# Moving the cache decay, the first page loads, the convolution's norm and the last two tails in a decoder step

## The diff under test

Decay moves into heads_prepare: its page numbers and gathers are issued at that stage's start, its two big tiles lie where attention's output will be, and its arithmetic stands among that stage's. The page table and the first four quads of pages (16 pages) are loaded there too. The bias loads of attention are issued by GpSimd. conv_norm is dropped as a stage, and its steps stand in first_tokens, whose sixteen gates are now ordered all attention gates first, then all convolution gates; w_out is loaded later. The tail of tile 7 takes three ticks from the end of its values, that of the sample tile stands whole in one tick behind its last values.

```diff
 def heads_prepare(nc, sh, io, z, qkvT, qkvS, vtok, pages, att_at):
+        lfp = s.over("lf_pages", [P, NG, PAGE * H], F32, att_at)
+        run = s.over("running", [P, NG, H, PAGE], F32, att_at + 4 * NG * PAGE * H)
         @block.sync
+            for g in range(NG):
+                sp.dma_start(ptc[:, g:g + 1], ...).then_inc(e["pt_loaded"], 16)
+            pages.load_table(sp)
             sp.wait_ge(e["q_scaled"], 1)
...
+            for g in range(NG):
+                sp.wait_ge(e["excl_ready"], H * (g + 1))
+                sp.dma_start(sh.ex_s[g], run[:, g, :, :]).then_inc(e["stored"], 16)
+            pages.load_first(sp)
             sp.wait_ge(e["rows_stored"], 16 * (9 + NG * SD))
-            sp.wait_ge(e["stored"], 16 * 6)
+            sp.wait_ge(e["stored"], 16 * (6 + NG))
         @block.gpsimd
+            pool.wait_ge(e["pt_loaded"], 16 * NG)
+            for g in range(NG):
+                pool.indirect_dma_start(lfp[:, g, :], None, ...).then_inc(got[g], 16)
+            ...                                    # the mask tri, as in cache_decay
         @block.vector
...
             dve.tensor_scalar(a[:, :], cum[:, :], -1.0, None, ALU.mult).then_inc(e["ln_ready"], 2)
+            for g in range(NG):
+                dve.wait_ge(got[g], 16)
+                ...                                # 8 running sums and a copy, as in cache_decay
             for t in range(NT + 1):                # the copies of v
...
+            for g in range(NG):
                 dve.wait_ge(e["later_ready"], NG)
                 ...                                # as in cache_decay
-def cache_decay(nc, sh, io): ...

+class Pages:
+    def load_quad(self, sp, r, row, at, cache):
+        sp.load(self.regs, self.table[0:1, row, at:at + QUAD])
+        for p in range(QUAD):
+            page = sp.snap(self.regs[p], min_val=0, max_val=cache.shape[1] - 1)
+            sp.dma_start(self.ring[:, r, p, :], cache[0, ds(page, 1)]...).then_inc(self.page_in[r], 16)
+    def load_first(self, sp):
+        sp.wait_ge(self.table_loaded, 16 * (BD + 1))
+        for q in range(4):
+            self.load_quad(sp, q, 0, q * NPAGES, self.io["cache_k"])

 def attention(...):
         @block.sync
-            ...                                    # the nine loads of the table
             for hd in range(2):
                 load_head(hd)
-            sp.wait_ge(e["table_loaded"], 16 * (BD + 1))
-            for q in range(4):
-                load_step(q)
-            load_bias(0)
...
-                    if j == base[g] - 3:
-                        load_bias(g)
         @block.gpsimd
+            def load_bias(g):
+                if g:
+                    pool.wait_ge(e["pc_made"], NI * g)
+                    pool.wait_ge(e["pn_made"], g)
+                for b in range(GRP):
+                    for q in range(SD):
+                        row = GRP * q + b
+                        pool.dma_start(lg[row::GRP * SD, 0:L]..., sh.ex_s[g, ...]...).then_inc(sh.bias_loaded, 16)
+                        pool.dma_start(lg[row::GRP * SD, L:L + SD], ...).then_inc(sh.bias_loaded, 16)
...
+            for g in range(NG):
+                load_bias(g)

-def conv_norm(nc, sh, yT): ...
 def first_tokens(...):
         @block.sync
-            for k in range(KD):
-                sp.dma_start(wout[:, k, :], wo[:, k, :]).then_inc(e["wout_loaded"], 16)
...
+                if y == KD + 3:
+                    sp.wait_ge(e["yT_made"], CK)
+                    for k in range(KD):
+                        sp.dma_start(wout[:, k, :], wo[:, k, :]).then_inc(e["wout_loaded"], 16)
         @block.tensor
+            means()
             for y in range(NG2):
                 gate(y)
+                if 1 <= y <= NCH:
+                    variance(y - 1)
                 project(y)                         # project(KD) waits for yT_made
         @block.scalar
+            for c in range(NCH):
+                squares(c)
             for y in range(NG2):
+                if 2 <= y <= 1 + NCH:
+                    root_y(y - 2)
+                if y == 6:
+                    for k in range(CK):
+                        silu(k)
         @block.vector
             for y in range(NG2):
+                if 1 <= y <= NCH:
+                    invert_y(y - 1)
+                if 3 <= y <= 2 + NCH:
+                    scale_y(y - 3)
+                if y == 7:
+                    for k in range(CK):
+                        finish_y(k)

 def experts(...):
     def tail_at(t):
-        return v_end(t) + {0: 6, 1: 2}.get(t, 0) if t < NT else v_end(NT - 1) + 4
+        return v_end(t) + {0: 6, 1: 2}.get(t, 0) if t < NT else v_end(t) + 1
+    TAIL = (1, 2, 3, 4, 5, 5, 6, 7, 8)
+    def tail_step(t, x):
+        if t == NT - 1:
+            return tail_at(t) + (0, 0, 0, 1, 1, 1, 1, 1, 2)[x]
+        return tail_at(t) + (TAIL[x] if t < NT else 0)
+    SUM, NORM, TURN, GATE0, GATE1, PLE0, PLE1, ROOT2, FINISH = range(9)
-    LAST = tail_at(NT) + 9
+    LAST = tail_at(NT)
```

More of the change, by code:

```diff
@@ L416, in _, with __init__, load_table, heads_prepare @@
             dve.tensor_copy(tok[:, :], pb[1][0:NS, :]).then_inc(e["tok_copied"], 1)
-def heads_prepare(nc, sh, io, z, qkvT, qkvS, vtok):
+PAGES_AT = 191 * 1024
+class Pages:
+    def __init__(self, nc, s, io):
+        self.io = io
+        self.ring = s.over("pages", [P, 4, QUAD, AW], F32, PAGES_AT)
+        self.table = s.over("table", [1, 2, BD * NPAGES], I32, PAGES_AT - 8 * BD * NPAGES)
+        self.lowest = PAGES_AT - 8 * BD * NPAGES
+        self.table_loaded = s.sem("table_loaded")
+        self.page_in = [s.sem(f"pages_loaded{r}") for r in range(4)]
+        self.regs = None
+    def load_table(self, sp):
+        pt = self.io["page_table"]
+        sp.dma_start(self.table[:, 0, :], pt.rearrange("(a b) n -> a (b n)", a=1)).then_inc(self.table_loaded, 16)
+        for g in range(NG):
+            for b in range(GRP):
+                at = GRP * NPAGES * g + b
+                sp.dma_start(self.table[:, 1, at:at + GRP * (NPAGES - 1) + 1:GRP], pt[GRP * g + b:GRP * g + b + 1, :],
+                             allow_slow_non_contiguous=True).then_inc(self.table_loaded, 16)
+    def load_quad(self, sp, r, row, at, cache):
+        sp.load(self.regs, self.table[0:1, row, at:at + QUAD])
+        for p in range(QUAD):
+            page = sp.snap(self.regs[p], min_val=0, max_val=cache.shape[1] - 1)
+            sp.dma_start(self.ring[:, r, p, :], cache[0, ds(page, 1)].rearrange("a k h d -> k (a h d)"))\
+                .then_inc(self.page_in[r], 16)
+    def load_first(self, sp):
+        self.regs = [sp.alloc_register(f"page{p}") for p in range(QUAD)]
+        sp.wait_ge(self.table_loaded, 16 * (BD + 1))
+        for q in range(4):
+            self.load_quad(sp, q, 0, q * NPAGES, self.io["cache_k"])
+def heads_prepare(nc, sh, io, z, qkvT, qkvS, vtok, pages, att_at):
     with Scope(nc, "prep") as s:
@@ L426, in heads_prepare @@
         onesrow = s.sb("onesrow", [H, SEQ])
+        ptc = s.sb("page_of_row", [P, NG], I32)
+        lfp = s.over("lf_pages", [P, NG, PAGE * H], F32, att_at)
+        run = s.over("running", [P, NG, H, PAGE], F32, att_at + 4 * NG * PAGE * H)
+        tot = s.sb("totals", [P, NG, H])
+        later = s.sb("later", [P, NG, H])
+        tri = s.sb("tri", [P, P])
+        assert nc.sbuf_base <= pages.lowest
+        decay = s.ps("later")
         kb, vb, lb = [s.ps(f"k{i}") for i in range(2)], [s.ps(f"v{i}") for i in range(2)], s.ps("l")
         names = ("k_turned v_turned k_copied v_copied lf_turned q_scaled dve_step act_step "
-                 "z_ready exp_ready ln_ready keep_made stored rows_stored lf_copied pool_step")
+                 "z_ready exp_ready ln_ready keep_made stored rows_stored lf_copied pool_step "
+                 "pt_loaded tri_step tri_made summed later_ready excl_ready")
         e = {n: s.sem(n) for n in names.split()}
         block = s.block()
-        mx = 32
+        got = sh.lf_gathered
         @block.sync
         def _(sp):
+            for g in range(NG):
+                sp.dma_start(ptc[:, g:g + 1], io["page_table"][GRP * g:GRP * g + GRP].rearrange("b (n a) -> (b n) a", a=1))\
+                    .then_inc(e["pt_loaded"], 16)
+            pages.load_table(sp)
             sp.wait_ge(e["q_scaled"], 1)
@@ L488, in _ @@
             last.then_inc(e["lf_turned"], 1)
+            pe.wait_ge(e["tri_made"], 1)
+            pe.wait_ge(e["summed"], NG)
+            for g in range(NG):
+                pe.matmul(decay[:, g * H:(g + 1) * H], tri[:, :], tot[:, g, :], start=True, stop=True)\
+                    .then_inc(e["later_ready"], 1)
         @block.scalar
@@ L516, in _ @@
             dve.tensor_scalar(a[:, :], cum[:, :], -1.0, None, ALU.mult).then_inc(e["ln_ready"], 2)
+            for g in range(NG):
+                dve.wait_ge(got[g], 16)
+                lf3 = lfp[:, g, :].rearrange("p (k h) -> p h k", h=H)
+                for h in range(H):
```

(109 more changed lines are left out.)

128 lines of the change are left out of this document (35 added, 93 removed).

## What the kernel has to compute

```python
# every cached row's decay: the log forget values after it
lfp = cache_lf[page_table].reshape(Bd, L, H)
excl = lax.cumsum(lfp, axis=1, reverse=True) - lfp
s_past = einsum('bqhd,bkhd->bhqk', q, kp) * scale + swapaxes(excl, 1, 2)[:, :, None, :] + cnew_t[..., :, None]
# the convolution branch: layer norm over 512 channels, then silu
y = jax.nn.silu(layernorm(y + b_dw, ln_g, ln_b)) @ w_conv_proj
merged = sigmoid(ga) * att + sigmoid(gc) * conv
h = h + merged @ w_out
h = h + peer(rmsnorm(h, g_ffn), w_pq, sub_keys, exp_u, exp_v)   # 8 heads x 16 experts of each token
# the tail of each token
h = h + (p_i @ w_ple) * sigmoid(rmsnorm(h, g_ple) @ w_ple_gate)
return rmsnorm(h, g_final)
```

## The kernel as it stood

| | before |
|---|---|
| median of 3 runs, us | 4361.41 (4353.93 to 4361.58) |
| profiled execution: its time, its span, us | 4353.03, 4351.3 |
| TensorE matmul busy | 2584.5 us (59%) |
| VectorE busy | 2406.3 us (55%) |
| GpSimd busy | 2149.7 us (49%) |
| ScalarE busy | 737.2 us (17%) |
| share of the chain that ended last: DMA, GpSimd, TensorE, VectorE, issue | 26, 16, 10, 9, 9% |

### Its profile

How to read it: one execution, slowest core, us unless ns; L and a number is a source line. 1 busy time by engine, 2 the same in 40 slices (tenths; PEclk the granted TensorE clock), 3 DMA queues, 4 the chain that set the end, 5 groups by cost and what they waited for, 6 DMA issues and landing times.

```text
span 4351.3 us, 41460 instructions
## 1 busy us (share of the span) xinstructions
PE 2584.5 (59%) x12341; PEld 1280.0 (29%) x12341; DVE 2406.3 (55%) x7829; ACT 737.2 (17%) x1258; POOL 2149.7 (49%) x2210
## 2 busy tenths in 40 slices
PE   6982988977869966567743434343343343344466
PEld 5981645536645632222210101010010010010012
DVE  3012565532258976566655766666666767666301
ACT  2011634521112211011102101011010111111001
POOL 2310000004024566566766676767767767667672
PEclk9995999898989988788866656565665566656588
DMA  4106777576297999899999999999999999999993
GB/s 133 44 23 179 253 266 250 188 270 186 91 322 285 326 394 408 336 411 409 405 402 405 355 409 388 409 390 409 409 392 403 408 392 396 409 387 399 392 409 153
DMA packets 525240, 1402.88 MB, mean 322 GB/s; under 512 B 53007, under 2 KB 166344, under 8 KB 523734
## 3 DMA queue, kind: packets, MB, share of 16 engines
q0 software_dynamic: 304416, 1108.48, 64.8%
q1 hardware_dynamic: 215806, 283.16, 20.0%
q10 hardware_dynamic: 4800, 8.65, 0.5%
HBM read 1355.89 MB, written 44.63 MB: 322 GB/s over the span
## 4 chain that ended last, share of the span: by engine, by line
DMA 26%; POOL 16%; PE 10%; DVE 9%; issue 9%; SPq 1%; ACT 0%; DVEq 0%; POOLq 0%; PEldq 0%
DMA exp_U<-in_exp_u,exp_idx 12%; DMA exp_V<-in_exp_v,exp_idxT 12%; POOL exp_V L1907 8%; POOL exp_U L1890 8%; PE exp_ps_y L2033 5%; DVE exp_U L2314 5%; PE exp_ps_w L2065 2%; DVE exp_picked L2300 1%; DMA exp_U<-in_exp_v,exp_idxT 1%; PE exp_ps_w L1943 1%; POOL exp_U L1907 1%; SPq L1805 1%; PE exp_ps_w L1953 1%; DMA keys_wk<-key_weights 1%; DVE exp_si L2264 0%
## 5 line engine op out<-in xcount | busy, mean ns | idle before, releaser
L2314 DVE CUSTOM_DVE_ANT_0 exp_U<-exp_ps_x,exp_U 128x1024 f32<-128x1024 f32 x1056 | 1259.5, 1222 | 771.5 <-DMA exp_U<-in_exp_u,exp_idx 770.8
L2033 PE MATMUL exp_ps_y<-exp_V,exp_spread 128*32 128x512 f32 x3968 | 797.2, 944 | 1353.8 <-DMA exp_V<-in_exp_v,exp_idxT 1353.3
L1890 POOL DMA_INDIRECT exp_U<-in_exp_u,exp_idx x1056 | 1003.3, 950 | 520.0 <-DVE exp_dots L2314 258.1
L1907 POOL DMA_INDIRECT exp_V<-in_exp_v,exp_idxT x992 | 944.0, 952 | 496.0 <-issue 264.4
L2033 PEld LDWEIGHTS exp_ps_y<-exp_V,exp_spread 128*32 128x32 f32 x3968 | 156.8, 147 | 1931.5 <-issue 1930.6
L1325 POOL CAST first_w_high<-first_gate_w 128x1024 fp32r<-128x1024 f32 x16 | 17.0, 1062 | 661.9 <-DMA first_gate_w<-in_w_in 627.1
L2300 DVE SCALAR_TENSOR_TENSOR exp_picked<-exp_iota,exp_tif,exp_cidx 128x70 f32<-128x70 f32 x1056 | 230.1, 287 | 2.3
L822 PE MATMUL att_ps_x<-all_ident,att_pages 128*128 128x128 f32 x1024 | 142.4, 283 | 55.0 <-DMA att_pages<-in_cache_k 50.5
L1943 PE MATMUL exp_ps_w<-exp_late_keys,exp_late_u 128*128 128x512 f32 (+1 forms) x384 | 174.7, 608 | 0.0
L985 ACT ACTIVATE att_kT<-att_ps_x 128x512 f32<-128x512 f32 x256 | 140.0, 599 | 194.6 <-PE att_ps_x L822 194.5
L335 PE MATMUL inproj_ps_b<-inproj_x_high,inproj_w_high 128*128 128x352 f32 x480 | 157.5, 328 | 17.9 <-POOL inproj_w_low L324 17.9
(11 more groups left out here) (325 smaller groups left out, 3892.5 us busy)
## 6 DMA issues: line engine op xcount, KB each, us to landing
att_pages<-in_cache_k SPq DMA_DIRECT2D x256, 256.0 KB, 3.8
att_pages<-in_cache_v SPq DMA_DIRECT2D x256, 256.0 KB, 5.1
exp_U<-in_exp_u,exp_idx POOLq DMA_INDIRECT x1056, 9.0
exp_V<-in_exp_v,exp_idxT POOLq DMA_INDIRECT x992, 9.0
inproj_w<-in_w_in SPq DMA_DIRECT2D x20, 512.0 KB, 4.0
first_gate_w<-in_w_in SPq DMA_DIRECT2D x16, 512.0 KB, 5.7
keys_w<-in_w_pq SPq DMA_DIRECT2D x16, 512.0 KB, 7.0
key_weights<-keys_wk SPq DMA_DIRECT2D x4, 2048.0 KB, 8.5
```

The source lines that it names most:

```text
L1890: pool.indirect_dma_start(U[:, r % NU, :], None, io["exp_u"][0], bass.IndirectOffsetOnAxis(idx[:, tile_of(n) % 2, h * TOPK + k:h * TOPK + ...
L1907: pool.indirect_dma_start(ring[:, at, :], None, io["exp_v"][0], bass.IndirectOffsetOnAxis(idxT[:, t % 2, token:token + 1], 0))\
L2033: x = pe.matmul(yb[f][g * NS:(g + 1) * NS, :], spread4[:, g, m, :], ring[:, at, f * 512:(f + 1) * 512], start=m == 0, stop=final, skip_gro ...
L2314: dve.tensor_tensor_reduce(out=row, in0=xb[:, :], in1=row, scale=1.0, scalar=0.0, op0=ALU.mult, op1=ALU.add, accum_out=dots[:, n % 2, k:k ...
```

## A guess before measuring

Where the change acts, the prediction took serial starts of stages, not an engine, to bound the kernel. Gains of 26 + 15 + 28 + 15 = 84 us off 4361.4 gave 4277 us, between 4255 and 4305.

## On the chip

Change in run time: -1.3%.

The changed kernel takes 4300.84 us (median of four runs, 4288.96 to 4303.26) against 4361.49 us (4353.93 to 4361.89): a ratio of 0.9865, with a 95% interval of 0.9851 to 0.9879. Its profiled execution took 4299.5 us with a span of 4297.8, which is 53.5 us less than the span before.

The account below looks back on a forecast made before the run.

Parts of the forecast that it names:

- Attention starts 26 us sooner: Start of attention: with decay and table loads inside the heads' preparation, first page transposes move from 399.71 to near 373 us.
- The wait for pages behind it goes, 15 us: After attention's first transposes: bias loads on GpSimd's queue remove most of TensorE's 16.65 us wait for pages, gaining 15 us.
- The norm in the merging stage, 28 us: Convolution's norm moved into the merging stage: 42.6 us less about 8 for means and 7 for variances, gaining 28 us.
- The tails, 15 us: End of the expert stage: the previous tile's tail moves among the last values, keeping 15 of some 23 us.
- The rival named for a slower kernel: Logits in attention: GpSimd's 64 strided bias transfers at over 3 us each make TensorE stand, 4375 us; slower given 0.03.

## Afterwards

### Why the prediction was right, and where it was off

The prediction was 4277 us, in a range of 4255 to 4305, and the kernel took 4300.84 against 4361.49 before. The direction was right and the sum too large: 84 us expected, 60.6 measured by the medians, 53.5 by the two traces.

The main cause of the measured gain is that two stretches in which stages stood one behind another have gone from the path: attention's first page transpose moved from 399.7 to 372.7 us, and the part from attention's end to the key weights shrank from 216.2 to 188.8 us. With the norm put back as a stage of its own, the kernel's time against before was 0.57% (25 us) higher than with the whole change, and with the decay and first loads put back it was some 0.7% (30 us) higher, of which the traces show 22 to 25. The new places of the tails add 11 to 13 us.

Point by point:

- Attention starts 26 us sooner: right, 27.0 us. The reasoning, that only two stores and sixteen page issues stay behind the preparation's last store, is what the queue shows (358.90 and 360.90 us).
- The wait for pages behind it goes, 15 us: this is the step that failed. The prediction held that pages came late because the bias loads stood before them in SyncE's queue, and that with these on GpSimd's queue the wait would go; it put nothing for what the two do to each other in the DMA engines. Attention became 6.7 us longer instead (1.3 and 4.6 us in two other traces with the same attention).

  The premise on the queue was right: before, the bias was issued from 401.60 us on, the next page at 426.13, and TensorE went on at 431.75, 32.0 us behind its first transposes. With the bias on GpSimd the next pages were issued 10.1 us behind the first transposes instead of 26.4, but took 13.5 us to land (the DMA engines at a busy share of 0.97, moving 175 GB/s), where four pages took 3.3 with the bias back on SyncE, and TensorE went on after 31.7 us. With only the bias loads back on SyncE's queue it was 33.7 us, and attention took 551.5 us against 559 to 564. With three quarters of these transfers left out (values missing, so not a kernel to use) the first stop vanished and attention fell to 534.7 us, the kernel to 4271.47 us.

  So moving the loads exchanged a wait for issue against a wait for landing. At the change of the group of sequences the exchange was a loss: one stop of 10.95 us for a K page before, two of 8.8 and 9.8 us for V pages now. Another 5.0 us is a stop for a head's keys, whose load now stands behind the first pages. All waits of TensorE for loads in attention, without the one ahead of its first transposes, come to 51.2 us before and 53.9 after. Laid out in pieces of 16 KB instead of 512 bytes, the transfers on GpSimd's queue left the two stops at 9.8 and 8.4 us; that it is their 8 rows at a time is not shown.
- The norm in the merging stage, 28 us: right, 27.4 us (24 to 27 against other traces). The matmuls of the sums stayed on TensorE, the reciprocals, the activations and the loads of the first weights went beside them, and the row of gates was not stretched: without the 7.6 us for squares it is 159.8 us from the first projection to the key weights, against 160.6 before.
- The tails, 15 us: right in mechanism, too large by some 4 us. From the last value to the end it is 23.5 us less, and the last value comes 12.7 us later behind tile 7's sum, because 17.4 us of gate matmuls stand in one piece ahead of the last two values. That leaves 10.8 us; with the tails put back the kernel's ratio was 0.30% (13 us) higher.

The terms that the traces show are 27.0, -6.7, 27.4 and 10.8 us. Together with 1.4 us in the key weights that is 59.9, and the rest of experts took 6.4 us more in this pair of traces, which is within what that stage varies: in six traces with the new tails it took 3113.9 to 3120.0 us together with them. With the old tails it took 3123.6 us before, and 3129.8 with the tails alone put back. The medians are 60.6 us apart; that this is the sum without the 6.4 us is likely and not shown.

The measured time lies 4 us inside the upper end of the range. It fell inside because the other three terms held and the range had 28 us of room upwards; of the 15 us for the second term none came.

The rival named for a slower kernel was that GpSimd takes over 3 us for each bias transfer, with 4375 us as the outcome; that figure does not follow, since twice 32 transfers at 3 us are 192 us. GpSimd spent 0.7 us on one of 128 KB and 0.5 us on the small one beside it; its time was not the matter.

### What to carry to other kernels

Before moving a load to another queue because it stands ahead of a more urgent one, price both ends of the urgent load: when it is issued, and how long it then takes to land. Here the issue came 16 us sooner and the landing 10 us later for each page, and the engine that waited went on at the same time. Only with three quarters of the bias transfers left out did the stop go. Issuing the same bias in fewer, larger transfers from the one queue, whose pace was set by issuing, was not tried. A stage boundary is worth the whole time from one stage's last needed result to the next stage's first work, and merging pays in full as long as the engine on the path gets no more work: 24 to 27 us here. Work that is moved ahead of an end should go in pieces no longer than the gaps that it is to fill.

### What the runs showed of the hardware

SyncE's queue spent 0.60 us on issuing a transfer of 128 KB into 8 rows and 0.58 us on one of 0.1 KB, so the pair of them, 1.26 us apart, moved 104 GB/s at most, with the DMA engines at a share of 0.43. With pages beside them both together moved about 200 GB/s, at a busy share of 0.99; in the stretch from 600 to 625 us, with no bias under way, the rate was 403 GB/s. So a busy share near one does not say that the rate is the full one. A page of 256 KB took 13.5 to 14.4 us to land in the shared stretches, 3.3 behind the bias. The same 512-byte pieces went as packets of 512 bytes to 2 KB in SyncE's queue and not in GpSimd's. A second effect is TensorE's clock. The columns are span, busy times and counts of PE, PEld, DVE, ACT and POOL, granted clock, DMA share and GB/s; the changed kernel in three stretches, ahead of the two stops for V pages, with them and behind them:

```profile
600.00:625.00 25.00, 23.15 (x145) 10.52 (x144) 19.51 (x42) 8.14 (x16) 0.00 (x0) 1.00 1.05 403
628.00:662.00 34.00, 15.41 (x92) 8.62 (x91) 11.38 (x28) 2.46 (x7) 15.64 (x26) 0.67 0.99 217
662.00:700.00 38.00, 34.89 (x182) 21.32 (x177) 15.29 (x46) 15.93 (x32) 3.61 (x6) 0.66 0.60 182
```

The granted clock, 1.00 in the busy stretch, is 0.67 over the stops and still 0.66 over the 38 us behind them: after each stop eight matmuls of 512 columns took 1.94 us at the lower level, 1.2 GHz, where they had taken 1.09 at 2.4 GHz. The kernel before, with its one stop of 10.95 us, had 0.79 over 671 to 708 us. A stop for data so costs somewhat more than its own length. Over all of attention that comes to a few us: TensorE was busy 484.6 us for the same matmuls, against 480.12 before and 482.4 with three quarters of the bias left out.
